# Low parts of the expert tiles by VectorE alone, and the turned block rounded by ScalarE

### Which function is being tuned?

```python
def hier_moe(h, ...):          # h: 256 tokens x 1024; 4 groups of 8 experts; D = 1024, EXPERT_FF = 512
    g_idx = argmax(t @ w_rt_group + b_rt_group)        # one group for each token
    top_logit, top_idx = top_k(fine_sel, 2)            # two experts inside that group
    combine = sum(one_hot(expert_id) * weights)        # 256 x 32
    for e in range(32):
        hid = silu(t @ wg[e]) * (t @ wu[e])            # 1024 -> 512
        acc = acc + combine[:, e:e+1] * (hid @ wd[e])  # 512 -> 1024
    return acc
```

### Which lines change?

In the experts VectorE makes the low part of the whole tile in one instruction, and GpSimd none, from the fourth tile to the last; one semaphore (lo_dve) is waited for where there were two, and GpSimd's count is shifted behind the experts. The same holds for the dense branch, which does not run here. In the sparse branch the rounding copy of the turned block goes from VectorE to ScalarE, behind the silu of the next block and ahead of the next tile's cast; VectorE then only subtracts.

```diff
-        lo_half = ctx.enter_context(nc.semaphore("lo_half"))
+        lo_dve = ctx.enter_context(nc.semaphore("lo_dve"))
         SHARED, SHARED_END = FIRST["experts"][0] + RING, FIRST["experts"][1]
-        HALF = TILE // 2
+        BY_DVE = SHARED_END - SHARED
...
+        def pool_count(n):
+
+            return n + 1 - (BY_DVE if isinstance(n, int) and n >= SHARED_END else 0)
 
         def load_tiles(sp, t0, t1):
-            for a, b, shared in ranges(t0 - RING, t1 - RING):
-                def load(m, slot, turn, _, shared=shared):
-
-                    pool_count, dve_count = sp.to_reg(m + 1), sp.to_reg(m - (SHARED - 1)) if shared else None
-                    sp.wait_ge(lo_done, pool_count)
-                    if shared:
-                        sp.wait_ge(lo_half, dve_count)
+            for a, b, part in ranges(t0 - RING, t1 - RING):
+                def load(m, slot, turn, _, part=part):
+
+                    if part == 1:
+                        sp.wait_ge(lo_dve, sp.to_reg(m - (SHARED - 1)))
+                    else:
+                        sp.wait_ge(lo_done, sp.to_reg(m + 1 - (BY_DVE if part == 2 else 0)))
                     sp.dma_start(raw[:, slot, :], stream[m + (ADA_TILES + RING)]).then_inc(landed[slot], 16)
                 each_tile(sp, a, b, load)
 
         def split_lo(pool, t0, t1):
-            for a, b, shared in ranges(t0, t1):
-                def lo(n, slot, turn, _, first=HALF if shared else 0):
+            for a, b, which in ranges(t0, t1):
+                if which == 1:
+                    continue
+
+                def lo(n, slot, turn, _):
                     pool.wait_ge(hi_done, n + 1)
-                    for c in range(first, TILE, PIECE):
+                    for c in range(0, TILE, PIECE):
...
-        def split_half(dve, m, slot):
+        def split_dve(dve, m, slot):
 
             dve.wait_ge(hi_done, m + 1)
-            nc.vector.tensor_tensor(wlo[:, slot, 0:HALF], raw[:, slot, 0:HALF], whi[:, slot, 0:HALF].bitcast(F32),
-                                    ALU.subtract).then_inc(lo_half, 1)
+            nc.vector.tensor_tensor(wlo[:, slot, :], raw[:, slot, :], whi[:, slot, :].bitcast(F32),
+                                    ALU.subtract).then_inc(lo_dve, 1)
 
         def tile_ready(pe, n, shared=False):
-            pe.wait_ge(lo_done, n + 1)
             if shared:
-                pe.wait_ge(lo_half, n - (SHARED - 1))
+                pe.wait_ge(lo_dve, n - (SHARED - 1))
+            else:
+                pe.wait_ge(lo_done, pool_count(n))
...
             def sparse_act(act):
+                def rounded(e, b, j):
+                    act.wait_ge(sp_t.sem, e * 4 + (j + 1))
+                    nc.scalar.copy(xh[0][:, j, b * P:b * P + P], ps(2)[:, 0:P]).then_inc(sp_h.sem, 1)
+
...
                         nc.scalar.activation(work[:, 10, (j % 2) * P:(j % 2) * P + P], ps(j % 2)[:, 0:P], ACT.Silu)\
                             .then_inc(sp_gate.sem, 1)
+                        if j >= 1:
+                            rounded(e, b, j - 1)
                         after(n, t0 + j if first else t0 - 2 + j, e)
                     if not first:
-                        for j in range(2):
-                            after(down_tile(e - 1, j), t0 + 8 + j, e - 1)
+                        after(down_tile(e - 1, 0), t0 + 8, e - 1)
+                    rounded(e, b, 3)
+                    if not first:
+                        after(down_tile(e - 1, 1), t0 + 9, e - 1)
...
                 def evacuate(e, b, j):
-                    dve.wait_ge(sp_t.sem, e * 4 + (j + 1))
                     x = slice(b * P, b * P + P)
-                    nc.vector.tensor_copy(xh[0][:, j, x], ps(2)[:, 0:P]).then_inc(sp_h.sem, 1)
                     dve.wait_ge(sp_h.sem, e * 4 + (j + 1))
                     nc.vector.tensor_tensor(xh[1][:, j, x], ps(2)[:, 0:P], xh[0][:, j, x].bitcast(F32), ALU.subtract)\
                         .then_inc(sp_r.sem, 1)
```

More of the change, by code:

```diff
@@ L164, in each_tile @@
                 body(n, n % RING, (n + ADA_TILES) // RING, n - t0)
-        lo_half = ctx.enter_context(nc.semaphore("lo_half"))
+        lo_dve = ctx.enter_context(nc.semaphore("lo_dve"))
         SHARED, SHARED_END = FIRST["experts"][0] + RING, FIRST["experts"][1]
-        HALF = TILE // 2
+        BY_DVE = SHARED_END - SHARED
         def ranges(t0, t1):
             cuts = [t0, min(max(SHARED, t0), t1), min(max(SHARED_END, t0), t1), t1]
-            return [(cuts[i], cuts[i + 1], i == 1) for i in range(3) if cuts[i] < cuts[i + 1]]
+            return [(cuts[i], cuts[i + 1], i) for i in range(3) if cuts[i] < cuts[i + 1]]
+        def pool_count(n):
+            return n + 1 - (BY_DVE if isinstance(n, int) and n >= SHARED_END else 0)
         def load_tiles(sp, t0, t1):
-            for a, b, shared in ranges(t0 - RING, t1 - RING):
-                def load(m, slot, turn, _, shared=shared):
-                    pool_count, dve_count = sp.to_reg(m + 1), sp.to_reg(m - (SHARED - 1)) if shared else None
-                    sp.wait_ge(lo_done, pool_count)
-                    if shared:
-                        sp.wait_ge(lo_half, dve_count)
+            for a, b, part in ranges(t0 - RING, t1 - RING):
[4 more added lines that the diff above has]
+                        sp.wait_ge(lo_done, sp.to_reg(m + 1 - (BY_DVE if part == 2 else 0)))
                     sp.dma_start(raw[:, slot, :], stream[m + (ADA_TILES + RING)]).then_inc(landed[slot], 16)
@@ L245, in t_unit @@
         def t_unit(pe, n, slot, outs, blocks, fresh):
-            pe.wait_ge(lo_done, n + 1)
+            tile_ready(pe, n)
             for t in range(blocks):
@@ L1928, in over_experts, with dve_after @@
                 down(EXPERTS - 1, 1)
-            def half_after(dve, n, slot):
+            def dve_after(dve, n, slot):
                 if not (isinstance(n, int) and n + RING >= t1):
-                    split_half(dve, n + RING, slot)
+                    split_dve(dve, n + RING, slot)
             def dense_pe(pe):
@@ L2015, in up @@
                             weigh(e + 1)
-                        half_after(dve, up_tile(e, j), up_slot(isinstance(e, int) and e == 0, j))
+                        dve_after(dve, up_tile(e, j), up_slot(isinstance(e, int) and e == 0, j))
                 def down(e, b):
                     for j in range(2):
-                        half_after(dve, down_tile(e, j), down_slot(isinstance(e, int) and e == EXPERTS - 1, j))
+                        dve_after(dve, down_tile(e, j), down_slot(isinstance(e, int) and e == EXPERTS - 1, j))
                 weigh(0)
@@ L2167, in up_down @@
                             evacuate(e, b, j - 1)
-                        half_after(dve, up_tile(e, j), up_slot(first, j))
+                        dve_after(dve, up_tile(e, j), up_slot(first, j))
                     if first:
@@ L2171, in up_down @@
                         return
-                    half_after(dve, down_tile(e - 1, 0), down_slot(False, 0))
+                    dve_after(dve, down_tile(e - 1, 0), down_slot(False, 0))
                     evacuate(e, b, 3)
-                    half_after(dve, down_tile(e - 1, 1), down_slot(False, 1))
+                    dve_after(dve, down_tile(e - 1, 1), down_slot(False, 1))
                     if starts_group(e):
```

### Where does the old version spend its time?

One profiled execution on the slowest core, in us unless ns is written; L12 is line 12 of the kernel. 1 busy time (PEld: TensorE's weight loads), 2 busy tenths in 40 slices (PEclk: granted clock), 3 DMA queues, 4 the chain that ended last, 5 costly groups with the idle time before them and its releaser, 6 DMA issues. The chain is left out here.

```text
span 3464.6 us, 44433 instructions
## 1 busy us (share of the span) xinstructions
PE 2943.9 (85%) x16419; PEld 2457.2 (71%) x16419; DVE 1536.9 (44%) x2344; ACT 1210.3 (35%) x1234; POOL 2032.8 (59%) x1411
## 2 busy tenths in 40 slices
PE   9799988678899989999896799877785888888886
PEld 3578866566678768787694699767684777777775
DVE  1431327653431333222536533467666555555553
ACT  0221225442311232121434433353421555555552
POOL 0454536875344524444264478456371999999991
PEclk9899999888999999999997799888897999999997
DMA  8322223443122212222133235233240787878870
GB/s 320 110 97 85 97 85 122 157 165 112 63 95 86 97 72 85 85 98 85 61 131 112 103 146 182 98 110 134 85 143 33 289 292 285 296 274 297 292 275 18
DMA packets 70873, 500.09 MB, mean 144 GB/s; under 512 B 7908, under 2 KB 9988, under 8 KB 10436
## 3 DMA queue, kind: packets, MB, share of 16 engines
q1 hardware_dynamic: 67680, 492.86, 39.4%
q10 hardware_dynamic: 3048, 5.18, 0.4%
HBM read 496.71 MB, written 1.29 MB: 144 GB/s over the span
## 5 line engine op out<-in xcount | busy, mean ns | idle before, releaser
L193 POOL TENSOR_TENSOR wlo<-raw,whi 128x512 fp32r<-128x512 f32 x1406 | 2032.3, 1479 | 1399.3 <-ACT whi L213 1295.0
L213 ACT CAST whi<-raw 128x2048 fp32r<-128x2048 f32 x443 | 844.7, 1907 | 1685.1 <-PE bank L229 1420.5
L227 PE MATMUL bank<-xm,whi 128*128 128x512 f32 (+1 forms) x2432 | 849.2, 349 | 126.9 <-DVE xm L414 48.6
L228 PE MATMUL bank<-xm,whi 128*128 128x512 f32 (+1 forms) x2432 | 840.0, 345 | 0.0
L229 PE MATMUL bank<-xm,wlo 128*128 128x512 f32 (+1 forms) x2432 | 839.0, 345 | 0.0
L227 PEld LDWEIGHTS bank<-xm,whi 128*128 128x128 f32 x2432 | 478.7, 197 | 195.9 <-issue 75.5
L229 PEld LDWEIGHTS bank<-xm,wlo 128*128 128x128 f32 x2432 | 478.6, 197 | 50.7
L228 PEld LDWEIGHTS bank<-xm,whi 128*128 128x128 f32 x2432 | 479.5, 197 | 48.9
L201 DVE TENSOR_TENSOR wlo<-raw,whi 128x1024 fp32r<-128x1024 f32 x189 | 256.2, 1356 | 314.8 <-ACT whi L213 314.7
L227 PE MATMUL bank<-whi,hid 128*128 128x256 f32 x1024 | 303.3, 296 | 63.1 <-POOL wlo L193 55.0
L227 PE MATMUL bank<-hid,whi 128*128 128x512 f32 (+1 forms) x704 | 264.7, 376 | 45.4 <-DVE hid L736 45.4
(11 more groups left out here) (348 smaller groups left out, 3557.7 us busy)
## 6 DMA issues: line engine op xcount, KB each, us to landing
raw<-stream SPq DMA_DIRECT2D x470, 1024.0 KB, 4.8
h<-x_t ACTq DMA_DIRECT2D x1, 2048.0 KB, 10.0
out<-work ACTq DMA_DIRECT2D x1, 1024.0 KB, 4.8
late_rows<-tmp ACTq DMA_DIRECT2D x36, 4.0 KB
work<-constants ACTq DMA_DIRECT2D x1, 320.0 KB, 2.9
tmp<-constants ACTq DMA_DIRECT2D x1, 256.0 KB, 5.4
work<-constants ACTq DMA_DIRECT2D x1, 256.0 KB, 4.6
work<-p_t ACTq DMA_DIRECT2D x1, 256.0 KB, 2.6
```

Source lines behind the costliest of these rows:

```text
L193: last = nc.gpsimd.tensor_tensor(wlo[:, slot, part], raw[:, slot, part], whi[:, slot, part].bitcast(F32), ALU.subtract)
L213: nc.scalar.copy(whi[:, slot, :], raw[:, slot, :]).then_inc(hi_done, 1)
L227: pe.matmul(out, w_hi, x_hi, start=start, stop=False, skip_group_check=True)
L228: pe.matmul(out, w_hi, x_lo, start=False, stop=False, skip_group_check=True)
```

### What were the times without the change?

| | |
|---|---|
| time, median of 3 | 3460.91 us (3459.53 to 3462.19) |
| profiled execution, time / span | 3466.36 us / 3464.6 us |
| busy: TensorE (PE) | 2943.9 us, 85% |
| busy: GpSimd (POOL) | 2032.8 us, 59% |
| busy: VectorE (DVE) | 1536.9 us, 44% |
| busy: ScalarE (ACT) | 1210.3 us, 35% |
| read from HBM | 496.71 MB |

### Did it help?

Run time went down by 2.2%.

The changed kernel takes 3387.47 us, the median of four runs (3381.14 to 3388.01), against 3461.55 us for the kernel before in runs beside it (3459.53 to 3469.62). The ratio is 0.978, with a 95% interval of 0.976 to 0.980: 74 us less. The profiled execution after is the shortest of its four (3381.14 us, span 3379.4), so the two traces differ by a little more than the medians do, 85 us.

What follows compares the result with a forecast made beforehand. GpSimd's low parts were taken to pace the experts at 3.5 us a tile; without them 3.2 to 3.25 us, so 0.25 to 0.3 us over 189 tiles saves 47 to 57 us: 3412 us, range 3388 to 3440 us.

Steps and rivals of the forecast that it cites:

- The pace before: In one stretch of the experts GpSimd, busy 99.46 of 100 us with 57 pieces, was taken to need 3.5 us a tile.
- The saving: Over 189 shared tiles of the experts, 0.25 to 0.3 us less each, 47 to 57 us in all.
- GpSimd paces the kernel before, and TensorE's idle time goes to its low parts: In the experts GpSimd is busy 99.46 of 100 us; TensorE, busy 89.1 us, idles mostly for GpSimd's low parts.
- VectorE's pass of 2,048 columns at about 2.3 us: VectorE's low part of a whole expert tile, at about 1.04 ns a column, takes about 2.3 us.
- the load at 4.8 us: After a low part is done, a load into the ring of raw takes 4.8 us to land.
- The turn of three slots (load, cast, low part) as the next limit: Ring of raw after the change: 4.8 + 1.91 + 2.3 + about 0.2 us of handovers = 9.2 us, 3.07 us a tile.
- The DMA engines' own work: In the experts DMA, at a share of 0.82 of 3.5 us, needs 2.9 us a tile.
- TensorE's floor of 3.1 us: In the experts TensorE is busy 89.1 us over 28.5 tiles, 3.1 us each.
- four loops of nearly one length: Slots 3.07, TensorE 3.1, DMA 2.9, VectorE about 3.1 us a tile will not all run at their floor: 3.2 to 3.25.
- The rounding copy leaves VectorE for ScalarE, which has time to spare: The copy, about 0.29 us in four of six tiles, goes ahead of ScalarE's cast, which has over half a microsecond spare.
- The way to the other side: Low part, weighting, rounding, subtraction and turning become one serial chain behind TensorE's tile: 3.6 us a tile, about 3480 us; slower 0.06.

### Why the time fell by half as much again as was predicted

The forecast was 3412 us, 49 us less, with 3388 to 3440 us as the range. Measured were 3387.5 us, 74 us less. The direction was right, and so was the mechanism, that GpSimd's part of the low parts paces the experts and leaves with the change. One term of the sum, the pace before the change, was too small, and the time came out just below the range.

**The main cause.** Before the change VectorE and GpSimd each made half of every low part, and this sharing was no parallel work. GpSimd's piece of 512 columns took a median of 1.31 us with VectorE's pass cut to 128 columns, and 2.87 us with a pass of 1,536 columns beside it. In the kernel before, with a pass of 1,024 columns, half the pieces took about 1.3 us and half about 2.3, 1.80 us on average. A tile's low part therefore kept GpSimd busy for 3.51 us, its two pieces of about 1.3 us and most of VectorE's 1.23 us on top (twice 1.80 is a little more, as the records of two pieces overlap by about 0.1 us), and that was 97% of its time. VectorE alone makes the whole in 2.29 us. The tile's pace fell from 3.62 to 3.18 us over 188 steps. With the low parts moved and the rounding copy left where it was, the kernel took 3382.6 us, the whole gain; with the copy moved alone 3464.3 against 3465.6 us, nothing. With GpSimd's two pieces left in place and only VectorE's pass cut to 128 columns it took 3399.4 against 3465.6 us, 66 us less with GpSimd's work unchanged.

The Trainium skill states this in "SBUF — State Buffer", under "SBUF: two separate sides": the port pair that VectorE and GpSimd share is an exclusive lock and not a split of bandwidth, also for a VectorE instruction with two inputs in SBUF against a GpSimd instruction that reads SBUF. The runs agree in the main (2.87 us where 1.29 us is the piece alone); of a pass of 1.76 us 1.58 us were lost, so the stop was 0.18 us short of whole.

Point by point:

- **The pace before: missed, and this is the step that failed.** The prediction took 3.5 us a tile, from 57 GpSimd pieces counted in one window of 100 us. That was a fast window, and a count that takes in the pieces cut off at both ends; 331 pieces in 600 us are 3.63 us a tile. The first and last start of VectorE's 189 passes, 2675.5 and 3356.4 us, stood in the line of the trace from which it took their duration, and give 3.62 us. The saving, put at 0.25 to 0.3 us a tile, was 0.44 in the two traces, and 74 us over 188 steps are 0.39 by the medians. With 3.62 us and the same 3.2 to 3.25 us after, the sum is 189 x (0.37 to 0.42) = 70 to 80 us, which holds the measured 74.
- **GpSimd paces the kernel before, and TensorE's idle time goes to its low parts: held.** With loads of half the size, which shortens the turn of the slots but not GpSimd's work, the kernel before took 3443.6 us, only 24 us less, and GpSimd was 99% busy. The prediction took GpSimd's time as its own work and did not see that VectorE's pass was in it; as it removed that time whole, the sum did not suffer.
- **VectorE's pass of 2,048 columns at about 2.3 us: held,** 2.29 us. So did the load at 4.8 us, unchanged although DMA's share rose from 0.80 to 0.87.
- **The turn of three slots (load, cast, low part) as the next limit, 3.07 us, and 3.2 to 3.25 us in practice: nearly held.** It is 3.18, 0.02 to 0.07 us a tile under the forecast, which is 4 to 13 us more gain. Halving the loads of the changed kernel took another 47 us off, down to 2.96 us a tile: the landing is what it waits for. The DMA engines' own work is 2.8 us a tile (0.87 of 3.18), where the prediction had 2.9, and did not bind.
- **TensorE's floor of 3.1 us: too high.** It was the busy share of a kernel that waits between tiles. With the loads halved TensorE hardly waits, and the same tiles take 2.96 us. The prediction set this floor just above the 3.07 us of the slots and counted it among four loops of nearly one length, from which it came to 3.2 to 3.25 us. So it had a part in the forecast, though only in the smaller of the two misses.
- **The rounding copy leaves VectorE for ScalarE, which has time to spare: right but worth nothing.** VectorE does without the room: the pace with the copy still on it is the same 3.18 us a tile.
- **The way to the other side, one serial chain of low part, weighting, rounding, subtraction and turn with 3.6 us a tile: did not come.** TensorE did wait for the turn, 33.5 us in 550 for the longest group of such waits, yet a tile took 3.18 us and not 3.6, and with the loads halved that group fell to 4.8 us in 520. By the measured 3.62 us of before, 3.6 us would have been no loss either: the same mis-sized term stands under this way.

The size of a load's part in the waits was seen only with half of it left out, which also halves what the DMA engines move; a fourth slot for raw, which would test it with the whole stream, was not tried.

### What carries over to other kernels?

Before counting on a second engine's help, look at whether its instructions grow when the first one runs: if the durations of one form of piece fall into two sets, or their mean stands well over that of the same form elsewhere in the kernel, as 1.80 over 1.36 us here, the two may be taking turns. Cutting one engine's pass short shows it, and the faster engine alone may be better than both. A stopped engine counts as busy in the profile, so a full busy row does not say that all of it is work. Take the pace of a repeated stage from the first and last start of one of its instructions over the whole stage, not from a count in a window. A busy share of an engine that waits between tiles overstates its work, as 3.1 against 2.96 us did here.

### What did the runs show of the hardware?

- A two-input float32 GpSimd instruction beside a two-input VectorE instruction, all in SBUF, was stopped for all but about 0.2 us of the other's time: it took 2.87 us instead of 1.29 beside a pass of 1.76 us (1.58 us more), and about 2.3 us instead of 1.3 beside a pass of 1.23 us (1.0 us more). The profile shows the stop as part of the instruction's own duration. The stop also works the other way: where GpSimd had begun first, VectorE's 1.23 us grew to a median of 2.12 us.
- A load of 1 MB took 4.8 us to land, one of half the size 3.7 to 3.8 us: the second half megabyte costs only about 1.0 us, so shortening a load shortens its landing by far less than in proportion.
- ScalarE's cast of 2,048 columns took 1.91 us on average in every one of these kernels (1.88 to 1.94 us each), whether VectorE and GpSimd shared the low parts beside it or VectorE made them alone.
